# Whole-precision product for the second down quarter of every expert pass

## The edit

`WHOLE = 5`: the quarter q 5 of every pass is no longer split. ScalarE makes no `w_hi` and VectorE no `w_lo` of it, and TensorE multiplies `raw` itself with the unrounded activation `g_whole` in full float32, one matmul for each 512 columns in place of three. VectorE's split of that half of the activation goes too. Since TensorE now reads `raw`, SyncE's load into the place of such a quarter waits for TensorE (`quarter_done`) in place of VectorE. q 4 and the up quarters stay as they were.

```diff
-WHOLE = None
+WHOLE = 5
...
-                nc.scalar.copy(g_hi[:, 1, 0:P], bank[3][:, 0:P]).then_inc(sem("slot_act_copied"), 1)
+                nc.scalar.copy(g_whole, bank[3][:, 0:P]).then_inc(sem("slot_act_copied"), 1)
...
-                pe.wait_ge(sem("slot_lo_done"), split_count(i + 1))
-                pe.wait_ge(sem("slot_act_lo"), 2 * s + q - 3)
-                w = quarter(n)
-                for c in range(2):
-                    ins = three(y_banks(tile)[c][:, :], [x[:, c * 512:(c + 1) * 512] for x in w],
-                                [x[:, q - 4, 0:P] for x in (g_hi, g_lo)], first, q == 5 and last_of_tile(s), False)
+                if q == 4:
+                    pe.wait_ge(sem("slot_lo_done"), split_count(i + 1))
+                    pe.wait_ge(sem("slot_act_lo"), s + 1)
+                    w = quarter(n)
+                    for c in range(2):
+                        ins = three(y_banks(tile)[c][:, :], [x[:, c * 512:(c + 1) * 512] for x in w],
+                                    [x[:, 0, 0:P] for x in (g_hi, g_lo)], first, False, False)
+                else:
+                    pe.wait_ge(sem(f"half_loaded{n % RING // 2}"), (n // RING + 1) * 16)
+                    pe.wait_ge(sem("slot_act_copied"), 2 * s + 2)
+                    whole = raw[:, ring(n)]
+                    for c in range(2):
+                        ins = mm(y_banks(tile)[c][:, :], g_whole, whole[:, c * 512:(c + 1) * 512], start=False,
+                                 stop=last_of_tile(s), skip_group_check=True)
...
-                if 1 <= s <= TILES:
-                    dve.wait_ge(sem("one_hot_stored"), s)
-                else:
-                    dve.wait_ge(sem("slot_act_copied"), 2 * s + 2)
-                V.tensor_tensor(g_lo[:, 1, 0:P], bank[3][:, 0:P], g_hi[:, 1, 0:P].bitcast(F32), ALU.subtract)\
-                    .then_inc(sem("slot_act_lo"), 1)
```

More of the change, by code:

```diff
@@ L414, in program @@
         (o_squares,) = carve(ATTENTION, 1024)
-        (_, _, _, _, e_act, selectors, comb, comb_t, route, slot_con, slot_route, logit_rows) = carve(0, TILES * D, TILES * D, NT * SLOTS, TILES * S, 1024, DENSE * P, NT * N_EXPERTS, S, 354, SLOT_CON_N,
-                          200, S)
+        (_, _, _, _, e_act, selectors, comb, comb_t, route, slot_con, slot_route, logit_rows,
+         g_whole) = carve(0, TILES * D, TILES * D, NT * SLOTS, TILES * S, 1024, DENSE * P, NT * N_EXPERTS, S, 354, SLOT_CON_N,
+                          200, S, P)
         def rounded(name, of, at, cols):
```

## The computation

```python
act = silu(einsum("nd,edf->nef", xt, w1)) * einsum("nd,edf->nef", xt, w3)   # d 1024, f 256
act = act * comb[:, :, None]            # the router's weight, zero for experts not chosen
y = einsum("nef,efd->nd", act, w2)      # down product, f 256 -> d 1024
```

## Baseline

| | |
|---|---|
| median of 3 runs | 970.76 us (963.09 to 972.96) |
| the profiled execution's own time | 970.76 us |
| its span, first to last instruction | 968.6 us |
| mean granted TensorE clock | 0.948 |
| busy: TensorE, VectorE, ScalarE, GpSimd | 90%, 51%, 47%, 48% |

### Profiler output for the unedited kernel

One profiled execution on the slowest core, in us unless ns is written; L12 is line 12 of the kernel. 1 busy time (PEld: TensorE's weight loads), 2 busy tenths in 40 slices (PEclk: granted clock), 3 DMA queues, 4 the chain that ended last, 5 costly groups with the idle time before them and its releaser, 6 DMA issues.

```text
span 968.6 us, 16268 instructions
## 1 busy us (share of the span) xinstructions
PE 873.0 (90%) x6282; PEld 777.1 (80%) x6282; DVE 492.6 (51%) x998; ACT 453.9 (47%) x694; POOL 466.7 (48%) x372
## 2 busy tenths in 40 slices
PE   4999977999999979499899798997979899999994
PEld 4888866999999968398888798987869788877773
DVE  4723264211121143814855634438349669889884
ACT  5265233644544435444555132323344448777761
POOL 5785755889988968167544233345647100000000
PEclk9999988999999999799998898988989799999998
DMA  7633414556455553144232112222432259999961
GB/s 288 229 131 131 174 55 142 174 176 213 175 173 183 204 176 131 45 154 142 96 131 88 45 45 88 89 88 89 163 139 93 82 186 356 355 353 358 348 258 43
DMA packets 23548, 159.59 MB, mean 165 GB/s; under 512 B 2992, under 2 KB 3520, under 8 KB 4800
## 3 DMA queue, kind: packets, MB, share of 16 engines
q1 hardware_dynamic: 21584, 155.20, 44.4%
q10 hardware_dynamic: 1904, 3.54, 1.0%
HBM read 157.68 MB, written 1.05 MB: 164 GB/s over the span
## 4 chain that ended last, share of the span: by engine, by line
PE 64%; DVE 22%; DMA 8%; ACT 3%; issue 2%; ACTq 0%; DVEq 0%; SPq 0%
PE bank L966 48%; DMA raw<-weights_dram 6%; DVE w_lo L2372 6%; PE bank L1368 3%; PE bank L1043 2%; PE bank L1055 1%; ACT w_hi L583 1%; PE bank L1533 1%; DVE work L1746 1%; DMA row<-dt_bias_dram 1%; PE bank L1630 1%; DVE tok L1686 1%; DVE stat L1672 1%; DVE stat L1671 1%; DVE stat L1673 1%
## 5 line engine op out<-in xcount | busy, mean ns | idle before, releaser
L537 POOL TENSOR_TENSOR w_lo<-raw,w_hi 128x512 fp32r<-128x512 f32 x368 | 466.5, 1300 | 286.9 <-ACT w_hi L574 286.6
L966 PE MATMUL bank<-h_hi,w_hi 128*128 128x256 f32 x856 | 251.9, 294 | 0.9 <-POOL w_lo L537 0.9
L966 PE MATMUL bank<-h_lo,w_hi 128*128 128x256 f32 x856 | 245.2, 286 | 0.0
L966 PE MATMUL bank<-h_hi,w_lo 128*128 128x256 f32 x856 | 244.9, 286 | 0.0
L574 ACT ACTIVATE w_hi<-raw 128x1024 fp32r<-128x1024 f32 x184 | 188.6, 1056 | 97.4 <-PE bank L966 82.4
L966 PEld LDWEIGHTS bank<-h_hi,w_hi 128*128 128x128 f32 x856 | 167.2, 195 | 6.4 <-issue 3.1
L966 PEld LDWEIGHTS bank<-h_lo,w_hi 128*128 128x128 f32 x856 | 167.3, 195 | 0.8 <-issue 0.5
L966 PEld LDWEIGHTS bank<-h_hi,w_lo 128*128 128x128 f32 x856 | 167.0, 195 | 0.0
L2372 DVE TENSOR_TENSOR w_lo<-raw,w_hi 128x1024 fp32r<-128x1024 f32 x108 | 127.2, 1221 | 20.1 <-ACT w_hi L583 19.8
L583 ACT ACTIVATE w_hi<-raw 128x1024 fp32r<-128x1024 f32 x108 | 108.9, 1053 | 45.2 <-DMA raw<-weights_dram 32.2
L966 PE MATMUL bank<-w_hi,g_hi 128*128 128x512 f32 x208 | 83.5, 401 | 4.0 <-DVE g_lo L2387 3.0
(11 more groups left out here) (346 smaller groups left out, 1302.8 us busy)
## 6 DMA issues: line engine op xcount, KB each, us to landing
raw<-weights_dram SPq DMA_DIRECT2D x146, 1024.0 KB, 4.8
x_sb<-x_dram SPq DMA_DIRECT2D x2, 512.0 KB, 4.6
work<-final_norm_dram ACTq DMA_DIRECT2D x2, 512.0 KB, 4.9
out_dram<-tok SPq DMA_DIRECT2D x1, 1024.0 KB, 4.0
work<-constants_dram ACTq DMA_DIRECT2D x1, 640.0 KB, 6.6
con<-constants_dram ACTq DMA_DIRECT2D x1, 584.0 KB, 5.4
work<-slot_constants_dram ACTq DMA_DIRECT2D x1, 454.0 KB, 5.6
work<-p_dram ACTq DMA_DIRECT2D x1, 256.0 KB, 7.5
```

The source lines that it names most:

```text
L537: ins = nc.gpsimd.tensor_tensor(w_lo[:, part], raw[:, part], w_hi[:, part].bitcast(F32), ALU.subtract)
L966: ins = mm(dst, a, b, start=start and n == 0, stop=stop and n == 2, skip_group_check=True)
```

## A guess before measuring

TensorE and the ring of loads were taken to run level in the expert passes. 16 turns at 10.85 us add 31.9, q 5 of passes 0 and 17 adds 0.6: 970.76 + 32.5 = 1003.3 us, range 996 to 1016.

## Timing with the edit

Run time went up by 4.3%.

| | before | after |
|---|---|---|
| median | 966.92 us (4 runs, 960.48 to 972.96) | 1007.77 us (4 runs, 1005.96 to 1010.86) |
| profiled execution, span | 970.76, 968.6 | 1007.87, 1006.1 |

The ratio is 1.0428, 95% interval 1.0365 to 1.0491: slower by 41 us in the medians. With its profiled execution and four further ones the changed kernel lies at 1004.98 to 1015.44. The forecast was 1003.3 in a range of 996 to 1016.

The account below looks back on a forecast made before the run.

Parts of the forecast that it names:

- the ring of loads: Expert passes: load, copy, two splits, next load, 8.3 us a turn plus some VectorE work, without TensorE in it.
- Full float32 product: In q 5: one 0.85 us matmul replaces three totalling 0.69, so q 5 takes 1.70 for 1.38, +0.32 a pass.
- the row from `rotate`: Trace records of full float32 matmuls in another stage, from which the prediction took 0.85 us a matmul.
- The new wait: Down half's load waits for TensorE's q 5; 7.6 us against at most 6.0 of cover, TensorE idle 1.6 to 1.9 a pass.
- The up halves: Two loads queued in SyncE behind the blocked down half's load; claimed hidden with 0.5 us to spare.
- The engines relieved: ScalarE and VectorE in the passes: VectorE's busy time falls 27 us; gain not subtracted from the forecast.
- 16 turns at 10.85, +31.9: Pass 0's to pass 16's end: 16 turns of the ring through TensorE, 173.6 us where 141.7 stood.
- the load's landing: Held down half's load, issue to landing: 4.9 us; bounds 4.7 (-3.2 us over 16 turns) to 5.6 (+11).
- 1: Rival: in the passes the load is hidden and only TensorE's added work counts, 973 to 977 us; chance 0.07.
- 2: Rival: in the passes the load is hidden and a float32 matmul costs only 0.46 us, 958 us; chance 0.02.
- 4: Rival: the two loads behind slow the down half's load to 6.5 us, +26 us, 1029 us; chance 0.05.
- The clock (3): Rival: the clock falls in the passes, half of each q 4 and q 5 at 1.2 GHz, +25 us, 1028; chance 0.06.

Follow-up runs that it names:

- The product without the wait: Changed kernel, but ScalarE copies q 5 unrounded into its own buffer and the load waits for that copy, not TensorE; 973.39 against 962.94 us, ratio 1.0068.
- the fourth profile: Changed kernel unaltered, profiled a fourth time: 1008.76 us, clock 1.00 in all seven stretches, 16 turns together 181.4 us.
- the second: Changed kernel unaltered, run again and profiled a second time: 1009.5 against 971.24 us, ratio 1.0453; profile of 1000.85 us.
- the first profile: Changed kernel's original profiled execution, 1007.87 us; mean of turns 2 to 16 11.65 us, clock under 1.00 in six of seven stretches.
- the run with the wait alone: Kernel before with only SyncE's new wait for TensorE's end of q 5, all quarters still split; 1033.88 against 962.94 us, ratio 1.0687.

## Afterwards

### Why the prediction was right

**What bounds.** Right: the ring of loads and TensorE were level, and what mattered was that TensorE wasn't in the ring. The product without the wait, against the change, is the proof: 6.5 against 41 us.

**Full float32 product.** 0.85 us forecast, 0.86 measured in place, q 5 1.73 for 1.70. A pass costs 0.35 or 0.36 rather than 0.32 more when nothing else waits. By the four passes that the Trainium skill names in "FP8 and Floating Point Precision", section TensorE Precision Notes, at 0.23 us each, a matmul would have taken 0.92, an estimate; the measured 0.86 is nearer to the row from `rotate`.

**The new wait.** Every term of the turn is in the chain: load 4.87 (4.9), copy 1.07 (1.06), split 1.23 (1.22), activation split 0.21 and 0.14 of issue for 0.28 and hand-overs, q 4 1.63 from the split's end (1.38, with the first matmul's start in it), q 5 1.73 (1.70). Sum 10.85 forecast; the clean turns are mostly 10.8 to 11.0. The 16 waits are 1.8 us in the mean, forecast 1.6 to 1.9. The up halves were hidden, as forecast, with less to spare: 1 MB at 350 GB/s is 3.0 us and not 2.9, which leaves 0.3 of the 0.5 us.

**The engines relieved.** VectorE's busy time fell by 492.6 - 466.6 = 26.0 us, forecast 27 (1.22 + 0.28 is 1.5 us a pass; the 1.4 in the prediction's second paragraph was a slip), and gave nothing back.

**What was undersized.** The term "16 turns at 10.85, +31.9" measured +41.1 in the mean of four profiles (36.7 to 46.5). Two things fill the 9 us.

First the clock. I held the 84% busy turn against a stretch with 78% that kept 1.00 and gave its fall 0.06. That step missed: the prediction names a clock that leaves 1.00 as a sign of being wrong, and it left 1.00 in all four profiles, in 15 of 64 turns. The price of such a turn was well sized, 1.5 forecast and 1.6 measured; that only a quarter of the turns paid it kept the whole at 6.1 us in place of 25. A single quiet stretch was thin evidence for a gap that comes back sixteen times, and the same trace of the kernel before had others, such as this one with TensorE busy for 83%:

```profile
650.00:675.00 25.00, 20.75 (x203) 20.00 (x200) 19.03 (x30) 8.62 (x14) 10.49 (x9) 0.91 0.34 123
```

Second the load's landing. I took the median 4.9 and kept the longer ones for the range. Three us are left: clean turns are nearer 10.9 than 10.85, and some held loads took 5.3 to 6.1 us, which adds nearly 3 us in the fourth profile and next to nothing in the second. No run changes the landing alone. The forecast DMA share of 80% and 290 GB/s came out at 67 to 71% and 258 to 276 GB/s up to 925 us of the first profile, whose turns were the longest, and 309 GB/s in the best stretch of the fourth.

**Where luck came in.** 1003.3 lies only 4.5 us from the measured 1007.77, though the term is short by 9. The forecast started from the 970.76 us of one execution, 3.8 us above the median of 966.92, and that hid part of the miss. It had not been foreseen that an execution carries 9 us of chance ahead of the passes. And had the clock fallen as often as in the run with the wait alone, in 13 of 16 turns, it would have cost some 21 us in place of 6, an estimate from the 1.6 us a turn, and the time would have left the range.

**The rivals.** That the load is hidden (1 and 2) fails by the 16 waits and turns of 10.9 us. That the two loads behind slow the held one to 6.5 us every time (4) fails by its 4.7 to 4.9 in most turns. The clock (3) came in part, beside the forecast and not in its place.

### What to carry to other kernels

When a buffer's last reader changes, follow the loads: write down the turn from release to release (load, copy, split, product) and compare it with the work that the last reader has in stock, here 7.6 us of load and preparation against 6.0. The same unsplit product one quarter earlier (976 us) or from a copy of its own (973 us) avoids most of the loss, but neither beats the kernel before (963 us on that chip): where TensorE is full, a full float32 matmul of 0.86 us is dearer than three reduced ones of 0.69.

### What the runs showed that was not expected

- The granted clock fell behind gaps of only 1.8 to 2.1 us (once 3.1), one in each turn of 11 us: in 15 of the changed kernel's 64 turns, in none of 48 with the gaps filled. The same program had between 1 and 7 such turns.
- The same code ahead of the passes took 9 us more in some executions than in others; in these the granted clock was 0.86 from 575 to 600 us, in the others 1.00.
- GpSimd and VectorE subtracting at the same time from SBUF: single splits of 2.29 us for 1.22, in a kernel that was 15 us slower.
- Loads of 1 MB queued behind another landed later: the median of all is 6.9 us in the changed kernel's passes and 4.9 before, while the first of a bunch mostly took 4.7 to 4.9.
